# Cross-attention's projections: the first keys go to the accumulators of the first values

## What was changed

The first keys of slot 0 (turn 4) now accumulate in banks 4 and 5, which held the first values, and ScalarE copies them from there. All other turns keep their banks. TensorE's wait ahead of turn 4 asks for the first two of the values' copies in place of all four; the wait for all four now stands ahead of slot 0 of turn 5, whose keys go to banks 0 and 1, in place of the wait for the copies of slot 0's keys. Slot 1 of turn 5 waits as before.

```diff
+            def tile_bank(turn, slot, j):
+
+                return m.bank[4 + j if turn == 4 and slot == 0 else 2 * slot + j]
+
...
-                        last = product3(nc, m.bank[2 * slot + j][:, 0:n], w_hi, w_lo, *x_tiles(k),
+                        last = product3(nc, tile_bank(turn, slot, j)[:, 0:n], w_hi, w_lo, *x_tiles(k),
                                         start=(k == 0), stop=(k == KD - 1))
...
-                pe.wait_ge(S.sem("v_out"), 2 * MT)
+                pe.wait_ge(S.sem("v_out"), MT)
                 for turn in range(4, 6):
                     for slot in range(2):
                         if turn > 4:
-                            pe.wait_ge(S.sem(f"moved{slot}"), 6)
+                            pe.wait_ge(*(S.sem("moved1"), 6) if slot else (S.sem("v_out"), 2 * MT))
                         tiles(turn, slot, MEM, lambda k: (mem_hi[:, k, :], mem_lo[:, k, :]))
...
-                            nc.scalar.activation(dst[:, 4 * (turn % 2) + 2 * slot + j, :], m.bank[2 * slot + j][:, 0:n],
+                            nc.scalar.activation(dst[:, 4 * (turn % 2) + 2 * slot + j, :], tile_bank(turn, slot, j)[:, 0:n],
                                                  ACT.Copy).then_inc(S.sem(f"moved{slot}"), 1)
```

## The program it belongs to

```python
def memory_cross_attention(h, mem_n, w_q, w_kv, w_o):      # h: 512 x 1024, mem_n: 256 x 1024
    q = (h @ w_q).reshape(b, s, X_HEADS, X_HEAD_DIM) * (X_HEAD_DIM ** -0.5)
    kv = mem_n @ w_kv                                      # 1024 -> 2048
    k = kv[..., :D_MODEL].reshape(b, m, X_HEADS, X_HEAD_DIM)
    v = kv[..., D_MODEL:].reshape(b, m, X_HEADS, X_HEAD_DIM)
    scores = jnp.einsum('bshd,bmhd->bhsm', q, k).astype(jnp.float32)
    p = jax.nn.softmax(scores, axis=-1).astype(v.dtype)
    o = jnp.einsum('bhsm,bmhd->bshd', p, v).reshape(b, s, D_MODEL)
    return o @ w_o
...
        x = x + memory_cross_attention(rmsnorm(x, xattn_norm[i]), rmsnorm(mem, mem_norm[i]), ...)
```

## Where the time went without the edit

| | us |
|---|---|
| median of 3 runs | 3962.67 |
| lowest, highest | 3957.22, 3963.47 |
| the profiled execution's own time | 3958.09 |
| its span in the profile | 3956.3 |
| TensorE busy in the span | 3836.1 (97%) |
| VectorE busy | 2188.5 (55%) |
| ScalarE busy | 1439.3 (36%) |
| mean granted clock of TensorE | 0.986 |

### Its profile

The page is one execution under the profiler, slowest core; times in us unless marked ns, Lnnn a source line. Parts: engine busy times, 40 slices in busy tenths (PEclk is TensorE's granted clock), DMA queues, the critical chain, the costliest instruction groups (busy, mean ns, idle before and its releaser), DMA issues. The chain is left out here.

```text
span 3956.3 us, 45742 instructions
## 1 busy us (share of the span) xinstructions
PE 3836.1 (97%) x17964; PEld 3085.1 (78%) x17964; DVE 2188.5 (55%) x2836; ACT 1439.3 (36%) x1853; POOL 33.0 (1%) x31
## 2 busy tenths in 40 slices
PE   9999999999999999999999999999999999999998
PEld 7888864988888888785597888866777888877886
DVE  5335756655334434575766434576647763547763
ACT  4322421443322332342244332356335542334531
POOL 0000000000000000000000000010000000000000
PEclk9999999999999999999999999999999999999999
DMA  3223220012222322321001322311322222222222
GB/s 132 95 90 108 86 75 0 1 43 96 97 92 89 108 100 83 108 86 54 1 1 65 106 95 87 109 31 36 127 73 85 95 90 102 101 77 89 95 90 80
DMA packets 53585, 314.64 MB, mean 80 GB/s; under 512 B 6734, under 2 KB 7568, under 8 KB 25556
## 3 DMA queue, kind: packets, MB, share of 16 engines
q1 hardware_dynamic: 53460, 312.94, 22.9%
HBM read 308.65 MB, written 2.10 MB: 79 GB/s over the span
## 5 line engine op out<-in xcount | busy, mean ns | idle before, releaser
L145 PE MATMUL bank<-hidden_hi,w_hi 128*128 128x512 f32 x2688 | 1052.2, 391 | 14.9 <-DVEq L363 7.1
L147 PE MATMUL bank<-hidden_hi,w_lo 128*128 128x512 f32 x2688 | 1048.5, 390 | 0.0
L146 PE MATMUL bank<-hidden_lo,w_hi 128*128 128x512 f32 x2688 | 1048.1, 390 | 0.0
L275 DVE TENSOR_TENSOR w_lo<-w_raw,w_hi 128x2048 fp32r<-128x2048 f32 (+1 forms) x276 | 568.3, 2059 | 383.4 <-ACT w_hi L270 377.3
L270 ACT ACTIVATE w_hi<-w_raw 128x2048 fp32r<-128x2048 f32 (+1 forms) x274 | 471.7, 1721 | 564.7 <-PE bank L147 528.9
L145 PEld LDWEIGHTS bank<-hidden_hi,w_hi 128*128 128x128 f32 x2688 | 506.0, 188 | 134.2 <-DVEq L262 16.0
L147 PEld LDWEIGHTS bank<-hidden_hi,w_lo 128*128 128x128 f32 x2688 | 505.8, 188 | 105.9
L146 PEld LDWEIGHTS bank<-hidden_lo,w_hi 128*128 128x128 f32 x2688 | 506.1, 188 | 104.9 <-issue 0.2
L147 PE MATMUL bank<-ffn_act_hi,w_lo 128*128 128x512 f32 x704 | 273.9, 389 | 0.0
L146 PE MATMUL bank<-ffn_act_lo,w_hi 128*128 128x512 f32 x704 | 273.9, 389 | 0.0
L145 PE MATMUL bank<-ffn_act_hi,w_hi 128*128 128x512 f32 x704 | 273.9, 389 | 0.0
(11 more groups left out here) (461 smaller groups left out, 5389.2 us busy)
## 6 DMA issues: line engine op xcount, KB each, us to landing
w_raw<-in_w_gu SPq DMA_DIRECT2D x131, 1024.0 KB, 4.8
w_raw<-in_w_down SPq DMA_DIRECT2D x96, 704.0 KB, 4.0
w_raw<-in_w_in SPq DMA_DIRECT2D x28, 1024.0 KB, 4.9
w_raw<-in_w_xattn SPq DMA_DIRECT2D x24, 1024.0 KB, 4.8
w_raw<-in_w_out SPq DMA_DIRECT2D x8, 1024.0 KB, 6.1
w_raw<-in_w_xattn_o SPq DMA_DIRECT2D x8, 1024.0 KB, 5.0
hyena_dft<-in_c_dft SPq DMA_DIRECT2D x6, 1024.0 KB, 10.0
w_raw<-in_w_qkv SPq DMA_DIRECT2D x6, 1024.0 KB, 4.8
```

The costliest lines, as they stand in the source:

```text
L145: nc.tensor.matmul(out, w_hi, x_hi, start=start, stop=False)
L146: nc.tensor.matmul(out, w_hi, x_lo, start=False, stop=False)
L147: return nc.tensor.matmul(out, w_lo, x_hi, start=False, stop=stop)
L275: nc.vector.tensor_tensor(self.lo[:, slot, 0:width], self.raw[:, slot, 0:width], self.hi[:, slot, 0:width].bitcast(F32), ALU.subtract)\
```

## On the chip

New time over old: 0.997, so close to no change.

| | before | after |
|---|---|---|
| median of 8 runs, us | 3963.61 | 3952.28 |
| lowest, highest | 3957.22, 3967.29 | 3948.46, 3955.3 |
| span of the profiled execution | 3956.3 | 3947.7 |
| TensorE busy | 3836.1 | 3834.9 |
| mean granted clock | 0.986 | 0.986 |

The ratio is 0.997 with a 95% interval of 0.996 to 0.998: about 11 us less, and by the interval 8 to 16.

A forecast was written before the change was run, and what follows sets the result against it. TensorE was taken to bound the kernel; 6.0 us of idle plus 3.1 us of slow clock sum to 9.1 us, from 3962.7 to 3953.6 us, between 3948 and 3959.

The forecast's parts named there:

- The wait for the copies sets the start of the keys: Ahead of the first keys, both layers: with banks 4 and 5 free, TensorE's idle goes, 2 x 3.0 = 6.0 us.
- The granted clock falls behind the idle: First keys, both layers: without the idle no clock fall, 1.7 us back in layer 1, 1.4 in layer 0, 3.1 together.
- Slot 1's weights are split in time: Keys of slots 0 and 1: slot 1's low part ends at 3464.1, slot 0's 48 matmuls at 3465.4, 1.3 us behind.
- Everything behind is shifted whole: All after the keys: shifted whole, except where later idle stretches meet the clock differently, 1.5 us either way.
- The way to a slower kernel: Three later key slots, both layers: late splits stop TensorE, 28 us lost against 9 won, 3981 us; chance of slower 0.03.

## Review

### Why the prediction was right: the idle and the slow clock behind it are what the change removes

The main cause of the 11 us is the lost standstill of TensorE ahead of the first keys. In each of the two layers TensorE stood idle for 2.97 us until ScalarE had copied the last values out of banks 0 and 1, and then ran some 16 key products 0.21 us apart in place of 0.12 (granted clock 0.60 over the 3.6 us behind the idle in layer 0 and 0.54 over 3.7 us in layer 1). Both are gone. Call the time from the start of the last value product to the start of the last key's copy the keys' stretch: it is 28.2 us in the kernel before and 23.45 in the kernel after, in both layers, 9.4 us less in all. The median moved by 11.3 us, with an interval of 8 to 16, so the stage accounts for the gain as far as the runs can tell.

Point by point:

- The wait for the copies sets the start of the keys, 3.0 us per layer, and banks 4 and 5 make it vanish. Right. With the keys in banks 4 and 5 but the old wait kept, the idle of 2.97 us and the time of before were back (ratio 1.0006, interval 0.9997 to 1.0015), so it is the wait and not the place that counts. The term was put at 6.0 us and measures 6.5: the keys' stretch without a fall of the clock is 26.70 us with the idle and 23.45 without, 3.25 us per layer. The quarter of a microsecond is there because the starts stood 3.36 us apart where 0.22 is the pace (3.14 us), and because the second key product came 0.22 us behind the first, in layer 0 too, where the clock had not fallen yet, while in the kernel after it comes 0.12 behind. The second part goes with the wait and not with the idle: with the wait filled with throwaway products the second key came 0.22 to 0.23 us behind the first as well, and as behind the idle the first key's weights were loaded only when its product started, not 0.22 us ahead.
- The granted clock falls behind the idle and gives back 3.1 us in all. Right in the mechanism and, for these two profiles, in the size: forecast were 1.4 us for layer 0 and 1.7 for layer 1, and one fall costs 1.47 us, two 2.9. Filled with throwaway products of the same length, with the first keys no earlier, the wait was followed by a clock of 1.00 in both layers, and the keys' stretch was 26.7 us. But the prediction took the fall for certain. Over the profiles of the seven kernels, two layers each, the same idle of 2.97 us was followed by it in four of five cases; an idle of 1.2 us in none of two, one of 6.3 us in both, and no idle in none of five. So in the mean the change gives back nearer 2.4 us (2 x 0.8 x 1.47, an estimate from those five cases) than 3. That the forecast sum of 9.1 us lies so near the 9.4 of the keys' stretch is in part luck: the idle was put 0.5 us too low, the clock 0.2 too high, and a fall happened to come in both layers of the profile.
- Slot 1's weights are split in time, with 1.3 us to spare. Right: low part ready at 3459.3 us, first use at 3460.6.
- Everything behind is shifted whole, but for 1.5 us either way from the clock. The 1.5 us was mis-sized: single parts of the kernel moved by up to 3.4 us. The profile after reached the stage 3.3 us later than the one before, with the same instructions ahead of it, and over seven profiles that point moved by 10 us along with the clock's losses (27.4 to 39.3 us of lacking clock). The runs of one kernel spread over as much: 3957.2 to 3967.3 us before. Between the last value products of the two layers the profile after was 8.1 us shorter, of which 4.7 are the keys of layer 0; the other 3.4 go with a tally of lacking clock that is 5.2 us smaller (17.2 against 12.0 us), of which the fall in the stage itself is only 1.7, in stretches that the change doesn't touch. Behind the last key's copy of layer 1 the profile after was 1.0 us longer. So the 9.4 us of the two seams, less 3.3, plus 3.4, less 1.0, give the 8.6 us between the two spans (rounded): that the three nearly cancel is luck. A pair of profiles can't tell such scatter from gain; the distance within the stage can.
- The way to a slower kernel, splits that fall behind and stop TensorE ahead of the later key slots, did not come up: the key copies follow each other every 2.88 us, as the 24 products of each cost (24 x 0.12), through all four slots.

The Trainium skill, TensorE: Matmul & The Clock Gate, section "What's actually happening", says that the array runs at 1.2 or 2.4 GHz by how busy it has lately been, and that the number of slow matmuls at the start of a kernel differs from run to run. The trace agrees on the two levels: the clock is 0.50 to 0.60 over the slow stretches behind an idle and 1.00 around them. Of the starts of kernels nothing was measured here, but the fall in mid-kernel varies too: the same idle was followed by it in four cases of five. The section "Back-to-back issue gap" of that page gives the gap of isolated matmuls of N columns as N / 1.2 ns at the lower level and N / 2.4 + 2.5 ns at the upper. An estimate from these figures for 256 columns is 213 and 109 ns. The rows, where each product has a weight load of its own, have 0.21 us at the lower level, which agrees, and 0.12 at the upper, which is slower; the measurement decides here.

The Trainium skill, PSUM — Partial Sum Buffer, section "Summary: rules for kernel authors", wants an engine that reads an accumulator while matmuls run to read another bank than they write (or at least another quadrant), guarded by a semaphore. The changed kernel does this: ScalarE copies from banks 0 and 1 at 3456.88 us in 1.06 us for two, as long as before, while TensorE writes banks 4 and 5 every 0.12 us without a gap. No run here broke the rule, so what that would do is not shown.

What stays open: whether the 1.9 us between the 9.4 of the stage and the 11.3 of the medians are more than scatter. With the change in layer 0 alone the median fell by 7.0 us (3.6 to 11), where the stage shows 4.7; with the idle doubled it rose by 3.5 us, where the stage shows 7.7. The deviations go both ways, and each lies within its interval.

### What to carry to other kernels

Where TensorE waits for another engine's copies of accumulators at the seam between two turns, look for banks that were emptied a turn earlier: rotating to them cost nothing that these traces show and moves the wait to where the copies are long done. If no bank is free, put the copies ahead of work that has slack: doing them before the split of the next weights cut the idle from 2.97 to 1.2 us and the keys' stretch by 3.3 of the 4.7 us. And count an idle TensorE at more than its length where the clock behind it is low, but judge a gain of a quarter per cent by a distance within the stage, since the clock elsewhere moves the span of one execution by as much.

### What the runs showed of the hardware that was not expected

The fall of the clock behind an idle is not settled by the idle alone: 2.97 us of it, with the same work on either side, was followed once by 1.00 and four times by some 16 products 0.21 us apart in place of 0.12, at a cost of 1.47 us. After 6.3 us of idle the clock had fallen before TensorE restarted (0.82 over the idle), so part of the slow stretch fell into the idle; the 4.3 us at 0.50 behind it still cost about half a microsecond more than the fall behind the short idle. And where the clock had not fallen, the second product behind the wait still came 0.22 us after the first and not 0.12, also where throwaway products had kept TensorE busy until the wait ended: there the first product's weights were loaded when it started, and in the changed kernel 0.22 us ahead.
